# Gated DeltaNet in a one-core transformer layer: unit norms of queries and keys applied to the data, or carried as per-token columns

## The chip, the core and the metric

The kernel runs on one core of one Trainium2 chip. The metric is the device time of one execution in microseconds (us), lower is better. The core has five engines that run their own instruction streams and meet only through semaphores: TensorE (PE, matmuls and transposes), VectorE (DVE), ScalarE (ACT, activation functions), GpSimd (POOL) and SyncE (SP, which only issues DMAs here). All sums go to PSUM, eight banks of 128 partitions by 512 fp32 numbers, which this kernel addresses as `ps[:, bank, :]`.

## What is computed

One layer: a mixing stage of two parallel parts, then cross attention to a memory, then SwiGLU. Only the gated DeltaNet part (GDN, 4 heads of 128) is touched, in chunks of 64 tokens:

```python
q = l2norm(q) * GD ** -0.5          # GD = 128; l2norm(x) = x * rsqrt(sum(x*x) + EPS)
k = l2norm(k)
kb, vb = k * beta, v * beta
a_mat = strict_lower(kb @ k.T * gamma)
t_mat = inverse(I + a_mat)
u, w  = t_mat @ vb, t_mat @ (kb * exp(decay))
qk    = q @ k.T * gamma
# scan over chunks, state S:
v_new = u - w @ S
o     = (q * exp(decay)) @ S + qk @ v_new
S     = S * last + (k * exp(decay_last - decay)).T @ v_new
o     = o * rsqrt(mean(o*o) + EPS) * g_out * silu(z)
```

The other part of the mixing stage is an indexed sparse attention (DSA) that keeps the top 256 keys per query; its top-k rounds run on VectorE in the gaps of other work.

## The kernel before

Activations are kept transposed, channels on partitions and tokens along the row. Every projection is a product of a 128-column weight unit with all 1024 tokens, done by `up_pe` as 48 matmuls of 128x512 in three splits (lines 397 to 399). GpSimd splits each weight unit into two parts ahead of it (lines 716 and 718), SP loads three units ahead.

**The prologue.** A loop over `u` in 0..11 projects the GDN channels, and `QKV` receives them after the causal convolution and SiLU. Then a loop over `v` in 0..15 projects the output gate and the DSA queries, keys and values. ScalarE moves each result from PSUM to `cacc` (line 1450) and issues a DMA of it to DRAM (line 1454, `dsa_spill`); before the meeting at the end of the loop it waits for the last of these DMAs. In the same loop the unit norms are made: ScalarE squares unit `v-2` into `sqg` (line 1458); TensorE adds its columns into one row of bank 4 (line 964, steps `st0` to `st7`, behind the projections `v` = 3 to 10); ScalarE takes the root of the bank into `sdT` (step `sd`, line 1461), VectorE the reciprocal into `rsT` (step `rs`, line 1771). Behind the projections `v` = 12, 13, 14 and 15 TensorE spreads four rows of `rsT` over all partitions each time (line 976, steps `bc0` to `bc15`), and VectorE multiplies queries and keys in place (`unit_norms`, line 1760, steps `n0` to `n15`). Between all this VectorE runs `top_rounds(3)` for each `v` up to 13 (lines 1723 and 1727).

**The meeting.** After the prologue TensorE, ScalarE and VectorE drain and wait for each other (`meet`, lines 279 and 280), because the GDN buffers lie where the projections' inputs were.

**The GDN stage.** `gdn_order` sets the order on every engine. Tokens are taken in four blocks `b` of four double chunks. `prep(b, ...)` has the parts `in` (transpose keys and values, multiply by the columns `nbed`, `erem` and `beta`, lines 999, 1802, 1807), `gq` (products of keys and queries, decay differences, two exponentials on ScalarE into `gam`, lines 1475 and 1476), `mask` (VectorE line 1813 and 1815, then GpSimd lines 780 to 786), `decay`, `x0`, five levels `y`/`z` of a triangular inverse, and `w`. The scan goes over chunk pairs `c` in 0..15: `scan_v(c)` makes `vn` (`u - w S`), `scan_s(c)` updates the state `S` (VectorE line 1854) and evicts the output (ScalarE line 1537, step `ot`). `prep` of block b+1 is interleaved with the scan of block b; from c = 12 the first parts of the DSA take that room (`dsa`, table `DSA_PARTS`). These touch the change: at c = 12 `squares(5)` ends the sums of squares of the outputs of the first six token tiles in `ss` (line 1500). At c = 13 part `on` runs before `scan_s(13)`: ScalarE takes the root in `o_rms` (line 1507, step `sd0`), VectorE does what is left of the top-k rounds and then `scale_o` (lines 1861 and 1866, steps `r0`, `on00`, `on01`). After `scan_s(13)` part `sq` runs on ScalarE (squares of DSA keys, line 1520) and TensorE (their sums, line 1106), two buffers in turn, so that each engine waits for the other. Part `bc` (TensorE line 1115, VectorE line 1894) closes the stage at c = 15. Then come a second `o_rms`, a meeting, a second `scale_o`, and transposes (lines 1126, 1135).

## Time and profile before

| | |
|---|---|
| time, median of 3 runs | 1922.3 us (1920.91, 1922.30, 1923.11) |
| the profiled execution, its own time | 1923.81 us |
| its span between first and last instruction | 1922.1 us |
| TensorE busy / VectorE / GpSimd / ScalarE | 94% / 55% / 37% / 27% of the span |
| mean TensorE clock granted | 0.965 of full |
| prologue loop over `v` | ends at the meeting, 549 us |
| GDN stage with the first DSA parts | 549 to 802 us |

The profiled execution is 1.5 us above the median of the runs. A span is counted from the first instruction; all times in rows below are us from there. A row of the timeline is start, duration, engine, line, operation, output<-input, shapes, count, and in brackets how long the engine had been idle and what released it.

### The profile page before, as it was taken

What the parts mean: (1) busy time and instruction counts of PE and PEld (TensorE: products, weight loads), DVE (VectorE), ACT (ScalarE), POOL (GpSimd) and SP (SyncE); (2) the same over time, 40 slices, a digit from 0 to 9 for tenths busy, and PEclk for the clock granted to TensorE, in tenths of its full rate; (3) what the DMA queues carried; (4) which work ended last, traced back from release to release, by engine and by line L of the source; (5) the groups of instructions that cost most, each with busy time, mean ns of one, the idle gap of its engine ahead of it and who ended that gap; (6) DMA issues with size and microseconds to landing.
All of it is one profiled execution on the core that took longest, in us unless ns stands there. A gap on an engine that the chain in (4) does not pass through costs nothing.

```text
span 1922.1 us, 28223 instructions
## 1 busy us (share of the span) xinstructions
PE 1805.2 (94%) x11097; PEld 1452.5 (76%) x11097; DVE 1059.9 (55%) x1751; ACT 513.1 (27%) x1034; POOL 716.4 (37%) x444
## 2 busy tenths in 40 slices
PE   6999999999977777799999999999999999999999
PEld 5888788777766666356787777788888888888887
DVE  4299889999858778656656347222213221322133
ACT  5366531111111123266504654100110010001000
POOL 4322233333343331056345215434244334443431
PEclk9999999999988888789999999999999999999999
DMA  7221011222220003000221000111111111111112
GB/s 227 74 59 34 23 45 52 69 85 85 94 89 2 2 2 133 12 1 2 88 66 55 23 22 25 53 55 44 44 55 46 53 44 55 44 45 53 44 44 87
DMA packets 112032, 102.42 MB, mean 53 GB/s; under 512 B 5131, under 2 KB 99390, under 8 KB 111678
## 3 DMA queue, kind: packets, MB, share of 16 engines
q1 hardware_dynamic: 109630, 92.67, 15.7%
q10 hardware_dynamic: 2304, 8.39, 1.1%
q8 instruction: 68, 1.11, 0.2%
q14 instruction: 30, 0.25, 0.0%
HBM read 87.42 MB, written 13.63 MB: 53 GB/s over the span
## 4 chain that ended last, share of the span: by engine, by line
PE 76%; DVE 15%; issue 3%; ACT 3%; SPq 1%; POOL 1%; DMA 0%; DVEq 0%; ACTq 0%
PE ps L1317 8%; PE ps L1319 8%; PE ps L1318 8%; PE ps L425 6%; PE ps L426 6%; PE ps L427 6%; PE ps L397 4%; PE ps L398 4%; PE ps L399 4%; DVE top L1723 3%; DVE cacc L1738 2%; DVE score L1727 2%; PE ps L937 2%; PE ps L1148 2%; PE ps L1173 2%
## 5 line engine op out<-in xcount | busy, mean ns | idle before, releaser
L716 POOL TENSOR_TENSOR WS<-WR,zero 128x1024 fp32r<-128x1024 f32 (+1 forms) x119 | 227.9, 1915 | 896.1 <-PE ps L399 314.9
L718 POOL TENSOR_TENSOR WS<-WR,WS 128x1024 fp32r<-128x1024 f32 (+1 forms) x119 | 300.3, 2523 | 9.4
L1317 PE MATMUL ps<-HS,WS 128*128 128x512 f32 x704 | 274.7, 390 | 3.2 <-DVE HS L333 3.2
L1319 PE MATMUL ps<-HS,WS 128*128 128x512 f32 x704 | 274.3, 390 | 0.0
L1318 PE MATMUL ps<-HS,WS 128*128 128x512 f32 x704 | 274.3, 390 | 0.0
L444 DVE TENSOR_TENSOR X<-X,ps 128x512 f32<-128x512 f32 x272 | 184.7, 688 | 155.8 <-PE ps L427 155.8
L2023 DVE TENSOR_TENSOR prod<-sil,ps 128x512 f32<-128x512 f32 x44 | 30.3, 688 | 394.7 <-PE ps L1319 394.7
L397 PE MATMUL ps<-HS,WS 128*128 128x512 f32 (+2 forms) x592 | 228.6, 386 | 7.5 <-ACT raw L1428 3.9
L398 PE MATMUL ps<-HS,WS 128*128 128x512 f32 (+2 forms) x592 | 225.5, 381 | 0.0
L399 PE MATMUL ps<-HS,WS 128*128 128x512 f32 (+2 forms) x592 | 225.1, 380 | 0.0
L1727 DVE MATCH_REPLACE8 score<-top,score 128x1024 f32<-128x1024 f32 (+2 forms) x192 | 166.9, 878 | 0.0
L1723 DVE MAX8 top<-score 128x8 f32<-128x1024 f32 (+2 forms) x192 | 161.3, 882 | 0.0
L1317 PEld LDWEIGHTS ps<-HS,WS 128*128 128x128 f32 x704 | 132.4, 188 | 31.1 <-DVE HS L333 3.8
L1319 PEld LDWEIGHTS ps<-HS,WS 128*128 128x128 f32 x704 | 132.3, 188 | 27.6
L1318 PEld LDWEIGHTS ps<-HS,WS 128*128 128x128 f32 x704 | 132.3, 188 | 27.3
L397 PEld LDWEIGHTS ps<-HS,WS 128*128 128x128 f32 (+1 forms) x592 | 111.8, 189 | 38.4 <-issue 17.2
L426 PE MATMUL ps<-WS,AS 128*128 128x512 f32 x352 | 137.0, 389 | 0.0
L427 PE MATMUL ps<-WS,AS 128*128 128x512 f32 x352 | 136.9, 389 | 0.0
L425 PE MATMUL ps<-WS,AS 128*128 128x512 f32 x352 | 136.9, 389 | 0.0
L1643 ACT ACTIVATE sil<-ps 128x512 f32<-128x512 f32 x44 | 26.4, 599 | 395.0 <-PE ps L1319 395.0
L399 PEld LDWEIGHTS ps<-HS,WS 128*128 128x128 f32 (+1 forms) x592 | 111.7, 189 | 22.1
L398 PEld LDWEIGHTS ps<-HS,WS 128*128 128x128 f32 (+1 forms) x592 | 111.9, 189 | 20.8
(282 smaller groups left out, 2894.5 us busy)
## 6 DMA issues: line engine op xcount, KB each, us to landing
WR<-in_w_gu SPq DMA_DIRECT2D x44, 512.0 KB, 3.8
WR<-in_w_in SPq DMA_DIRECT2D x36, 512.0 KB, 3.7
WR<-in_w_down SPq DMA_DIRECT2D x22, 512.0 KB, 3.6
X<-in_x SPq DMA_DIRECT2D x8, 1024.0 KB, 7.7
dsa_spill<-cacc ACTq DMA_DIRECT2D x12, 512.0 KB, 2.6
KW<-in_w_xkv SPq DMA_DIRECT2D x8, 512.0 KB, 4.9
WR<-in_w_out SPq DMA_DIRECT2D x8, 512.0 KB, 3.5
out<-X SPq DMA_DIRECT2D x8, 512.0 KB, 2.6
```

What stands on the lines that cost most here:

```text
L397: pe.matmul(acc, lo, src[:, 0, k, c:c + w], start=(k == 0), stop=False)
L398: pe.matmul(acc, hi, src[:, 1, k, c:c + w], start=False, stop=False)
L399: mm = pe.matmul(acc, hi, src[:, 0, k, c:c + w], start=False, stop=(k == KT - 1))
L425: pe.matmul(acc, xlo, whi, start=(s == 0), stop=False)
L426: pe.matmul(acc, xhi, wlo, start=False, stop=False)
L427: mm = pe.matmul(acc, xhi, whi, start=False, stop=(s == 1))
L716: pool.tensor_tensor(hi, w, bc(zero1[:, 0:1], [P, cols]), ALU.add).then_inc(w_hi, 1)
L718: pool.tensor_tensor(lo, w, hi.bitcast(F32), ALU.subtract).then_inc(w_split, 1)
L1317: pe.matmul(ps[:, b0 + half, :], lo, HS[:, 0, k, c], start=(k == 0), stop=False)
L1318: pe.matmul(ps[:, b0 + half, :], hi, HS[:, 1, k, c], start=False, stop=False)
L1319: mm = pe.matmul(ps[:, b0 + half, :], hi, HS[:, 0, k, c], start=False, stop=(k == KT - 1))
L1723: dve.max(top8[:, 8 * k:8 * k + 8], score[:, EOFF[t]:EOFF[t + 1]]).then_inc(topk, 1)
```

## The change

The norms are no longer multiplied into queries and keys. With r = 1/(sum(k*k) + EPS) per token and head (column `rk2`), the key norm enters the products a second time only through `beta`: the strictly lower matrix and the decay term of w take `bk2` = `rk2` * beta, and the values take `bk` = sqrt(`rk2`) * beta. The state then holds the unscaled version, and the query norm drops out against the output norm except in its epsilon, which becomes a column `eps_q` per token.

What it does on each engine:

- TensorE: the 16 spreading matmuls behind `v` = 12 to 15 are gone (steps `bc`). Behind `v` = 11 stand four 128x128 transposes of the eight rows of sums (step `cols`).
- ScalarE: the root of a whole bank (`sd`) becomes a copy of it (`rows`); a root of 32 columns (`rk`) is added at `v` = 12. Both roots of `o_rms` now wait for a VectorE step (`e0`, `e1`) and no longer for ScalarE's own squares.
- VectorE: the reciprocal of a bank and the 16 multiplications of `unit_norms` are gone; seven operations on 32 columns (`columns`) come at `v` = 12; `mean_o` puts one small operation ahead of each root in `o_rms`, the first behind the last top-k rounds of c = 13, the second ahead of the meeting.
- GpSimd: multiplies by `bk2` where it had `beta`.

```diff
-        g0p = steps("g0_pe", ["sums"] + [f"st{u}" for u in range(8)] + [f"bc{e}" for e in range(16)])
+        g0p = steps("g0_pe", ["sums"] + [f"st{u}" for u in range(8)] + ["cols"])
...
@@ TensorE, loop over v
-                if v >= 12:
-                    g0d.wait(pe, "rs")
-                    g0a.wait(pe, "last")
-                    for e in range(4 * (v - 12), 4 * (v - 12) + 4):
-                        u, half = e // 2, e % 2
-                        if e >= 4:
-                            g0d.wait(pe, f"n{e - 4}")
-                        g, j = 2 * (u % 2) + half, u // 2
-                        mm = pe.matmul(ps[:, 4 + e % 4, :], bc(pick(g, j), [32, P]), rsT[32 * g:32 * g + 32, :],
-                                       start=True, stop=True)
-                        g0p.mark(mm, f"bc{e}")
+                if v == 11:
+                    g0a.wait(pe, "rows")
+                    for k in range(4):
+                        mm = pe.transpose(ps[:, 6, k * P:(k + 1) * P], sqg[:, k * P:(k + 1) * P], ident[:, :])
+                    g0p.mark(mm, "cols")
@@ ScalarE, loop over v
                 if v == 10:
                     g0p.wait(act, "st7")
-                    g0a.mark(act.activation(sdT[:, :], ps[:, 4, :], ACT.Sqrt, bias=eps_t[:, 0:1]), "sd")
+                    g0a.mark(act.activation(sqg[:, 0:BANK], ps[:, 4, :], ACT.Copy), "rows")
...
+                if v == 12:
+                    g0d.wait(act, "rk2")
+                    g0a.mark(act.activation(gtmp[:, 0:32], rk2[:, :], ACT.Sqrt), "rk")
@@ ScalarE, output norm
             def o_rms(i, t0, t1):
-                ta.wait(act, f"q{t1 - 1}")
-                ta.mark(act.activation(gtmp[:, 4 * t0:4 * t1], ss[:, 4 * t0:4 * t1], ACT.Sqrt, bias=eps_t[:, 0:1],
-                                       scale=1.0 / GD), f"sd{i}")
+                td.wait(act, f"e{i}")
+                ta.mark(act.activation(gtmp[:, 4 * t0:4 * t1], gtmp[:, 4 * t0:4 * t1], ACT.Sqrt), f"sd{i}")
@@ VectorE, loop over v
             for v in range(14):
                 top_rounds(3)
-                if v == 9:
-                    g0a.wait(dve, "sd")
-                    g0d.mark(dve.reciprocal(rsT[:, :], sdT[:, :]), "rs")
...
-                if v >= 11:
-                    unit_norms(4 * (v - 11))
-            unit_norms(12)
+                if v == 12:
+                    columns()
             meet(2, dve)
@@ VectorE, output norm
+            def mean_o(i, t0, t1):
+
+                ta.wait(dve, f"q{t1 - 1}")
+                td.mark(dve.scalar_tensor_tensor(gtmp[:, 4 * t0:4 * t1], ss[:, 4 * t0:4 * t1], 1.0 / GD,
+                                                 eps_q[:, 4 * t0:4 * t1], ALU.mult, ALU.add), f"e{i}")
+
...
                 elif part == "on":
                     top_rounds(len(PAIRS) * ROUNDS)
+                    mean_o(0, 0, T_ON)
                     scale_o(0, 0, T_ON)
...
             gdn_order(prep, scan_v, scan_s, dsa)
+            mean_o(1, T_ON, TT)
             meet(2, dve)
             scale_o(1, T_ON, TT)
```

The new function on VectorE, whose operations are all 32 columns wide:

```python
def columns():
    sums = ps[:, 6, :].rearrange("p (k g r) -> p g k r", k=4, g=4)
    of_k, of_q = (t[:, :].rearrange("p (g k r) -> p g k r", g=4, k=4) for t in (rk2, eps_q))
    g0p.wait(dve, "cols")
    g0d.mark(dve.tensor_scalar(of_k, sums[:, :, :, 2:4], EPS, None, ALU.add), "ek")
    g0d.wait(dve, "ek")
    g0d.mark(dve.reciprocal(rk2[:, :], rk2[:, :]), "rk2")
    g0d.mark(dve.tensor_scalar(of_q, sums[:, :, :, 0:2], EPS * GD, EPS * EPS * GD, ALU.mult, ALU.add), "eq")
    g0d.wait(dve, "rk2")
    g0d.mark(dve.tensor_tensor(bk2[:, :], rk2[:, :], beta[:, :], ALU.mult), "bk2")
    ...
```

The program lists below are in program order on one engine, with the semaphores that a row waits for in brackets; line numbers are each kernel's own.

ScalarE where the prologue ends and the first exponentials of the GDN stage stand, of the kernel before (`gdn_pe` is TensorE's count in this stage, `met` the meeting):

```order
L1450 ACTIVATE cacc<-ps 128x512 [waits spilled1,unit_done]
L1450 ACTIVATE cacc<-ps 128x512
L1454 DMA dsa_spill<-cacc 128x1024 [waits up_freed]
L1475 ACTIVATE gam<-ps 128x512 [waits spilled1,spilled0,gdn_pe,met]
L1476 ACTIVATE gam<-ps 128x512
```

The same place in the changed kernel:

```order
L1446 ACTIVATE cacc<-ps 128x512 [waits spilled1,unit_done]
L1446 ACTIVATE cacc<-ps 128x512
L1450 DMA dsa_spill<-cacc 128x1024 [waits up_freed]
L1474 ACT_TABLE_LOAD [waits spilled1,spilled0,gdn_pe]
L1474 ACTIVATE gam<-ps 128x512 [waits met]
L1475 ACTIVATE gam<-ps 128x512
```

A load of the exponential's table has moved here, behind the wait for `gdn_pe`: the root at `v` = 12 now stands between the prologue's last exponential and this one.

ScalarE at c = 13, of the kernel before (`gpost_act` is ScalarE's own count of squares):

```order
L1528 ACTIVATE vn<-ps 128x256 [waits scan_pe]
L1507 ACT_TABLE_LOAD
L1507 ACTIVATE gtmp<-ss,eps_t 128x24 [waits gpost_act]
L1537 ACTIVATE QKV<-ps 128x2x128 [waits scan_pe]
L1520 ACTIVATE sqh<-kD 128x512 [waits qk_in1]
L1520 ACTIVATE sqh<-kD 128x512
```

And in the changed kernel, where `gpost_dve` is VectorE's count:

```order
L1526 ACTIVATE vn<-ps 128x256 [waits scan_pe]
L1506 ACT_TABLE_LOAD
L1506 ACTIVATE gtmp<-gtmp 128x24 [waits gpost_dve]
L1535 ACTIVATE QKV<-ps 128x2x128 [waits scan_pe]
L1518 ACTIVATE sqh<-kD 128x512 [waits qk_in1]
L1518 ACTIVATE sqh<-kD 128x512
```

Nothing has changed place, but the root waits for another engine. VectorE at c = 13 in the changed kernel, from its last top-k round on, shows what that engine does first:

```order
L1721 MAX top_65<-score 128x8 [waits topk] x2
L1725 MATCH_REPLACE score<-top_65,score 128x768 [waits topk]
L1725 MATCH_REPLACE score<-top_65,score 128x640 [waits topk]
L1861 SCALAR_TENSOR_TENSOR gtmp<-ss,eps_q 128x24 [waits gpost_act]
L1867 RECIPROCAL gtmp<-gtmp 128x24 [waits gpost_act]
L1872 TENSOR_TENSOR QKV<-QKV,gtmp 128x1536 [waits gpost_dve]
L1872 TENSOR_TENSOR QKV<-QKV,gtmp 128x1536
L1854 TENSOR_TENSOR S<-Sl,ps 128x512 [waits scan_pool,scan_pe]
```

Line 1861 is `mean_o`, step `e0`; it is the only new row here, behind the rounds and ahead of the reciprocal.

## Rows read from the trace of the kernel before

**Rows 1.** The page: the chain that ended last, by engine
```profile
PE 76%; DVE 15%; issue 3%; ACT 3%; SPq 1%; POOL 1%; DMA 0%; DVEq 0%; ACTq 0%
```

**Rows 2.** Timeline of TensorE, behind projection v = 12
```profile
508.44 0.39 PE L399 MATMUL ps<-HS,WS 128*128 128x512 f32 x1
508.75 1.14 PE L976 MATMUL ps<-rsT,ident 32*128 32x512 f32 x8
509.82 0.50 PE L397 MATMUL ps<-HS,WS 128*128 128x512 f32 x1
510.16 0.40 PE L398 MATMUL ps<-HS,WS 128*128 128x512 f32 x1
```

**Rows 3.** Chain that ended last, around the meeting: start, duration, what
```profile
546.50 2.61 DMA dsa_spill<-cacc
549.24 0.72 PE ps L999 x4
```

**Rows 4.** Timeline of VectorE in the prologue
```profile
489.38 3.35 DVE L1771 RECIPROCAL rsT<-sdT 128x512 f32<-128x512 f32 x1 [8.11 <-ACT sdT L1461]
492.65 0.13 DVE L1773 SCALAR_TENSOR_TENSOR nbed<-gtmp,beta 128x32 f32<-128x32 f32 x1
...
546.43 2.48 DVE L1760 SCALAR_TENSOR_TENSOR QKV<-QKV,ps 128x512 f32<-128x512 f32 x4 [6.68 <-PE ps L976]
```

**Rows 5.** Timeline: ScalarE's first exponential in the GDN stage, a table load behind a wait
```profile
556.91 0.60 ACT L1475 ACTIVATE gam<-ps 128x512 f32<-128x512 f32 x1 [10.45 <-PE ps L1017]
...
816.62 1.28 ACT L1553 ACT_TABLE_LOAD   x1 [7.21 <-DVE sm L1917]
```

**Rows 6.** Timeline of VectorE, first masking
```profile
557.60 0.69 DVE L1813 TENSOR_TENSOR Am<-ps,gam 128x512 f32<-128x512 f32 x1 [3.86 <-PE ps L1017]
```

**Rows 7.** Timeline of ScalarE at c = 13
```profile
759.88 1.28 ACT L1507 ACT_TABLE_LOAD   x1
761.17 0.32 ACT L1507 ACTIVATE gtmp<-ss,eps_t 128x24 f32<-128x24 f32 x1
762.07 0.38 ACT L1537 ACTIVATE QKV<-ps 128x256 f32<-128x256 f32 x1 [0.58 <-PE ps L1095]
762.35 1.14 ACT L1520 ACTIVATE sqh<-kD 128x512 f32<-128x512 f32 x2
```

**Rows 8.** Chain that ended last at c = 13, the first two of eight squares and sums
```profile
763.02 1.06 PE ps L1106 x2
...
764.11 0.64 ACT sqh L1520
...
764.79 1.06 PE ps L1106 x2
```

**Rows 9.** Timeline of VectorE at c = 13
```profile
764.78 0.30 DVE L1861 RECIPROCAL gtmp<-gtmp 128x24 f32<-128x24 f32 x1
...
768.46 0.68 DVE L1854 TENSOR_TENSOR S<-Sl,ps 128x512 f32<-128x512 f32 x1
```

**Rows 10.** Timeline of TensorE, the next product that reads the state
```profile
770.40 0.66 PE L1077 MATMUL ps<-S,wTt 128*64 128x128 f32 x8
```

**Rows 11.** Timeline at the second meeting
```profile
799.67 2.73 DVE L1894 SCALAR_TENSOR_TENSOR qD<-qD,cols_t,ps 128x512 f32<-128x512 f32 x4 [0.18 <-PE ps L1115]
...
802.49 6.28 PE L1126 MATMUL ps<-ident,vraw 128*128 128x128 f32 x32 [0.89 <-DVEq L279]
```

**Rows 12.** Windows of 2 us: length, busy PE PEld DVE ACT POOL, clock, DMA share, GB/s
```profile
756.00:758.00 2.00, 0.00 (x0) 0.00 (x0) 2.00 (x4) 0.00 (x0) 0.00 (x0) 0.98 1.04 420
758.00:760.00 2.00, 1.69 (x16) 1.57 (x16) 2.00 (x5) 0.51 (x2) 1.04 (x1) 0.50 1.03 422
...
762.00:764.00 2.00, 1.00 (x6) 0.28 (x4) 2.00 (x5) 1.42 (x3) 0.00 (x0) 1.00 1.02 408
```

**Rows 13.** Groups by shape, 480 to 800 us: busy us, mean ns, idle before
```profile
L1106 PE MATMUL ps<-sqh,blkw 128*32 128x512 f32 x32 | 12.5, 605 | 3.9 <-ACT sqh L1520 3.9
L1115 PE MATMUL ps<-rsH,ident 32*64 32x512 f32 x62 | 11.3, 1080 | 4.8 <-DVE rsH L1889 3.0 <-DVE qD L1894 0.9 <-DVE kD L1894 0.9
```

More of the change, by code:

```diff
@@ L131, in build_layer @@
         erem = small("erem", 32)
+        bk = small("bk", 32)
+        bk2 = small("bk2", 32)
+        rk2 = small("rk2", 32)
+        eps_q = small("eps_q", 32)
         lastb = small("lastb", 64)
@@ L164, in build_layer @@
         sqg = at("sqg", [P, SEQ], 203.5)
-        sdT = at("sdT", [P, BANK], 186)
-        rsT = at("rsT", [P, BANK], 188)
         kdec = at("kdec", [P, 2, 8 * P], 56)
@@ L476, in build_layer @@
         LV = range(1, 6)
-        g0p = steps("g0_pe", ["sums"] + [f"st{u}" for u in range(8)] + [f"bc{e}" for e in range(16)])
+        g0p = steps("g0_pe", ["sums"] + [f"st{u}" for u in range(8)] + ["cols"])
         g0a = steps("g0_act", ["beta", "abs", "exp", "ln", "ea"] + [f"sq{u}" for u in range(8)]
-                    + ["sd", "ed", "erem", "last"])
-        g0d = steps("g0_dve", ["z", "max", "sp", "g", "rs", "nbed"] + [f"n{e}" for e in range(16)])
+                    + ["rows", "ed", "erem", "last", "rk"])
+        g0d = steps("g0_dve", ["z", "max", "sp", "g", "ek", "rk2", "eq", "bk2", "nbed", "bk"])
         gp = steps("gdn_pe", ["k0", "k1", "v0", "v1", "GQ", "diff", "db0", "db1", "x0"]
@@ L490, in build_layer @@
         T_ON = 6
-        td = steps("gpost_dve", ["r0"] + [f"on0{h}" for h in range(2)] + ["r1"] + [f"on1{h}" for h in range(2)]
+        td = steps("gpost_dve", ["e0", "r0"] + [f"on0{h}" for h in range(2)] + ["e1", "r1"] + [f"on1{h}" for h in range(2)]
                    + [f"y{i}" for i in range(TT)])
@@ L1754, in _ @@
                 top_rounds(2)
-            def unit_norms(e0):
-                for e in range(e0, e0 + 4):
-                    u, x = e // 2, unit_of(e // 2, 8 * (e % 2), 8 * (e % 2) + 8)
-                    g0p.wait(dve, f"bc{e}")
-                    g0d.mark(dve.scalar_tensor_tensor(x, x, GD ** -0.5 if u < 4 else 1.0,
-                                                      by_chunks(ps[:, 4 + e % 4, :]), ALU.mult, ALU.mult), f"n{e}")
+            def columns():
[8 more added lines that the diff above has]
+                g0d.mark(dve.tensor_tensor(bk2[:, :], rk2[:, :], beta[:, :], ALU.mult), "bk2")
+                g0a.wait(dve, "ed")
+                g0d.wait(dve, "bk2")
+                g0d.mark(dve.scalar_tensor_tensor(nbed[:, :], gtmp[:, 96:128], -1.0, bk2[:, :], ALU.mult, ALU.mult), "nbed")
+                g0a.wait(dve, "rk")
+                g0d.mark(dve.tensor_tensor(bk[:, :], gtmp[:, 0:32], beta[:, :], ALU.mult), "bk")
             dve.wait_ge(consts, 2)
```

11 lines of the change are left out of this document (4 added, 7 removed).

## The prediction

> **What bounds the kernel now.** I read the page's chain first: TensorE holds 76% of it [rows 1]. So an edit counts where it makes TensorE wait or takes work out of its row, and I then followed the chain in order of time through the only two places that the diff touches, the prologue's tail (480 to 560 us) and the mixing scan (750 to 803 us), with the timeline of each engine beside it.
>
> In the prologue TensorE runs without a gap. The reader is to see in [rows 2] that the spreading group, eight short matmuls, stands between weight matmuls that start 0.23 us apart elsewhere, and pushes the next ones back. At its end the path leaves TensorE: the last projection is evicted, its DMA is issued at 546.50 and takes 2.61 us, and the transposes behind the meeting start at 549.24 [rows 3]. VectorE's last four multiplications run from 546.43 for 2.48 us, to 548.91 [rows 4]: they lie beside that DMA and end 0.2 us before it. This is the first thing to know about the change: most of the VectorE work that it removes is already hidden.
>
> In the GDN stage the path goes engine by engine. The first exponential starts when TensorE's decay differences are there, after 10.45 us of idleness [rows 5], and VectorE's mask follows it at 557.60, 0.09 us after that exponential ends [rows 6]. At c = 13 ScalarE and TensorE hand each other squares and sums in turn [rows 7, 8], while VectorE works through its top-k rounds up to 764.78 and reaches the state update at 768.46 [rows 9]; TensorE reads the state at 770.40 [rows 10]. There VectorE has 1.3 us in hand (768.46 + 0.68 = 769.14 against 770.40), ScalarE has nothing in hand.
>
> **The change part by part.**
>
> *Spreading matmuls, removed.* The weight matmuls start 0.23 us apart where nothing stands between them (48 of them in the 11 us of a projection). Without the group the two matmuls after the one at 508.44 would start at 508.67 and 508.90. The second starts at 510.16 [rows 2], so a group costs 1.26 us. Four groups are removed, behind v = 12, 13, 14, 15. The fourth stands behind the last projection, where the path already runs over eviction and DMA, and counts nothing. Three count: -3.8 us. This pulls the last projection, its eviction and its DMA forward alike, so the meeting comes 3.8 us earlier.
>
> *Four transposes of the sums, added* behind v = 11, where nothing hides them. Four 128x128 transposes take 0.72 us behind the meeting [rows 3], which is the lower bound; a whole spreading group with its return to the weight matmuls cost 1.26 us [rows 2], the upper. It is the same kind of work as the first and is followed by the same return as the second, but at a full clock where the first ran at a mixed one. I take 0.75 us.
>
> *VectorE in the prologue.* Gone are a reciprocal of 3.35 us with a wait of 8.11 us ahead of it and four times 2.48 us [rows 4]; seven operations on 32 columns come in, each near the 0.13 us of [rows 4], some with a hop to ScalarE: 1.5 us at most. VectorE would reach the meeting more than 20 us before the others. Nothing is queued there that could use it, since the number of top-k rounds at each place is fixed. Value 0. The cover is large: only if VectorE were late by those 20 us would these operations show.
>
> *ScalarE in the prologue.* The root of a bank becomes a copy, and a root of 32 columns comes at v = 12. That root waits for VectorE's `rk2` behind the rounds of v = 12; ScalarE has only one eviction per projection of about 12 us to do and gets there long before the next. Value 0 in the prologue.
>
> *A table load at the first exponential, added.* The root at v = 12 leaves the root's table in place, and the program list shows the load of the exponential's table behind the wait for TensorE. What a load behind a wait does can be seen later in this trace: at 816.62 it begins only when the wait of 7.21 us has ended, and its exponential starts 1.28 us later [rows 5]. The 10.45 us of idleness ahead of the first exponential thus don't hide it. VectorE waits for this exponential [rows 6], and GpSimd for VectorE; nothing there has slack. +1.28 us; the bounds are 0 (if the load ran during the wait) and 1.28. For the price of a switch the Trainium skill, page "ScalarE: Activation LUTs", section "What ACT_TABLE_LOAD costs", gives about 1283 ns for the load and about 1380 ns more for a drain. The load rows here agree with the first figure; none shows the second, and by the page's total this term would be an estimated 2.66 us and the sum 1.4 us higher.
>
> *The root of c = 13, which now waits for VectorE.* This is the dearest edit. Before, ScalarE took the root at 761.17 and was ready for the output's eviction when TensorE delivered it, at 762.07, and for the first squares at 762.35 [rows 7]. Now the root waits for `e0`, which VectorE executes behind its last rounds, at the place of the reciprocal of 764.78 [rows 9]. `e0` lasts about 0.13 us [rows 4], a hop some 0.05 us, the root 0.32 us of which about 0.25 us pass before the next instruction starts [rows 7]. So the eviction starts near 764.78 + 0.13 + 0.05 + 0.25 = 765.2 in place of 762.07: +3.1 us. Queued behind the waiting root are that eviction and the eight squares, and TensorE waits for each pair of squares [rows 8]. I find no slack behind it: squares, sums, scan c = 14, squares again and the DSA's root follow each other on these two engines until 782 us. VectorE itself gets its reciprocal 0.5 us later and the state update near 769.0 in place of 768.46, which is early for a TensorE that now reads it at 773.5. The bounds: +3.1 if no slack is there, and 0 only if the squares' exchange were not on the path, which [rows 8] contradict.
>
> *The second root*, ahead of the second meeting. VectorE is last there: its last multiplications end at 802.40 and TensorE goes on at 802.49 [rows 11]. Now `e1` (0.13), a hop, a root (0.3 as in [rows 7]) and a hop come between: +0.5 us, bounds 0.4 and 0.6.
>
> *Sum without the clock:* -3.8 + 0.75 + 1.28 + 3.1 + 0.5 = +1.8 us.
>
> *The clock.* TensorE's granted clock had gone from full to half (2.4 to 1.2 GHz) around 758 us, after a window of 2 us in which it had executed nothing, and was back at full in 762 to 764 [rows 12]. The new wait leaves TensorE idle from about 762.0 to 766.1, over 4 us, just ahead of the exchange of squares and sums. I expect these to begin at half clock. A matmul of 512 columns takes 605 ns in the one clock and 1080 ns in the group that ran at half [rows 13]; the 1.06 us that ScalarE waits for in a pair [rows 8] would become 1.9, +0.83 us for each pair. One or two pairs until the clock returns: +0.8 to +1.7 us, I take 1.2. None would be the lower bound, all eight pairs the upper, which is a rival below.
>
> Total: +3.0 us. The profiled execution has 1923.81 us for a span of 1922.1; its sum is then 1926.8. It lies 1.5 us above the median of the runs, so on the median the forecast is 1925.3, and as the small terms are more likely over- than under-counted I say 1925.0 us. That is no difference by the measure used here: 0.2%, 3.8 us, is about what a measurement of this kernel can tell from no change.
>
> **The rivals.**
>
> *The clock stays down (slower).* Place: the exchange at c = 13 and c = 14. If TensorE stays at half clock through both, eight pairs cost 8 x 0.83 = 6.6 us in place of 1.2, and the total is 3.0 - 1.2 + 6.6 = +8.4: 1930.7 us. For it: the group of line 1115 ran at half clock throughout, though it kept the engine busy [rows 13]. Against it: a few us of work after 758 brought the clock back [rows 12]. It decides from five pairs on (1.8 + 5 x 0.83 = 5.9 us, surely beyond 3.8); three pairs already reach 4.3. The Trainium skill, page "TensorE: Matmul & The Clock Gate", section "HAM oscillation — how this bites in real kernels", describes this: bursts with waits between them fall back to the half clock each time and start cold. [rows 12] agree for the fall.
>
> *The wait at c = 13 is covered.* If something else already held that exchange, the sum is -3.8 + 0.75 + 1.28 + 0.5 = -1.3: 1921.0 us. For it speaks only that VectorE is busy throughout; against it [rows 7, 8].
>
> *The switch costs twice.* A second stretch like the load itself, 1.28 us [rows 5], gives 3.0 + 1.3 = +4.3: 1926.6 us. This is where the page on ScalarE would put it. Against it: in [rows 5] the exponential follows the load at once, and ScalarE is empty at this place.
>
> *The removed work counts fully (faster).* All four groups, the last multiplications' 2.5 us, and both new waits covered: -5.0 - 0.2 + 0.75 + 0.5 = -4.0, or 1918.3 us. Only the 0.2 us between 548.91 and the DMA's end are to be won on VectorE, not 2.5, and two waits would have to vanish.
>
> **How the numbers follow.** My own case (+1.8 and a clock that costs 0 to 2.5 us, 1923 to 1927) 0.62; the covered wait 0.13; the clock stays down 0.13; the double switch 0.03; all counts 0.03; the remaining 0.06 for shifts of the clock elsewhere, either way. In my case about one in five lies above 1926.1, the limit of slower: 0.12. Slower: 0.12 + 0.13 + 0.02 + 0.02 = 0.29. Faster (below 1918.5): 0.05. Same: 0.66. The range that leaves out no more than two in ten goes from 1920.8, just below the covered wait, to 1930, just below a clock that stays down throughout.
>
> **What would show it.** In the changed trace: no matmul of 32x512 behind v = 12 to 15, the weight matmuls 0.23 us apart there, and one group of four transposes behind v = 11 of under 1.3 us; the first transposes behind the meeting near 546.2 us and again released by ScalarE's side, not VectorE's; VectorE idle for some 20 us before them; a table load on ScalarE after the decay differences and the mask 1.28 us later in relation to them. At c = 13 (about 1.8 us earlier on the clock of the trace, since -3.05 + 1.28 have passed) ScalarE's root starts right behind `e0`, and between TensorE's output product and its first sum of squares lie 4 us in place of 1.0. The windows there would show half clock. The prediction is wrong if the load sits inside the idle time, if TensorE's first sum comes as early as before, or if the clock holds or stays down.

## The result, and the profile after

| | changed kernel | kernel before |
|---|---|---|
| time, median | 1923.75 us (1921.24 to 1927.22, 20 runs) | 1918.14 us (1914.55 to 1924.25, 20 runs on the same chip) |
| ratio | 1.0030, 95% interval 1.0022 to 1.0039 | |
| profiled execution, its span | 1923.59 us, 1921.9 us | 1923.81 us, 1922.1 us |

The medians are 5.6 us apart; by the ratio the change costs 5.8 us (4.2 to 7.5), 0.3%. The time is inside the predicted range, and the difference is beyond the 0.2% that bounds "no difference". The two profiled executions are equally long, but the traced one of before lies 5.7 us above the median of its kernel here. So the two spans say little. What can be compared is the length of a stage, from one instruction's start to another's.

The page of the changed kernel, TensorE's totals and the chain by engine:

```profile
PE 1797.6 (94%) x11069; PEld 1450.6 (75%) x11069; DVE 1045.3 (54%) x1741; ACT 514.4 (27%) x1036; POOL 715.4 (37%) x444
...
PE 76%; DVE 16%; issue 3%; ACT 2%; SPq 1%; POOL 1%; DMA 1%; DVEq 0%; ACTq 0%
```

The shares of the chain are those of [rows 1] to within one point. A change of some us has to be sought in place. TensorE, the four transposes among the weight matmuls behind v = 11, the first transposes behind the meeting, the sums of squares at c = 13, the spreading at c = 15 and the transposes behind the second meeting:

```profile
496.21 0.39 PE L401 MATMUL ps<-HS,WS 128*128 128x512 f32 x1
496.44 0.60 PE L973 MATMUL ps<-ident,sqg 128*128 128x128 f32 x4
496.80 0.48 PE L399 MATMUL ps<-HS,WS 128*128 128x512 f32 x1
...
544.50 3.49 PE L995 MATMUL ps<-ident,QKV 128*128 128x128 f32 x16 [3.89 <-ACTq L281]
...
758.57 0.65 PE L1091 MATMUL ps<-vn,QKm 64*64 64x128 f32 x8
764.53 2.44 PE L1102 MATMUL ps<-sqh,blkw 128*32 128x512 f32 x4 [5.31 <-ACT sqh L1518]
767.17 2.43 PE L1102 MATMUL ps<-sqh,blkw 128*32 128x512 f32 x4 [0.20 <-ACT sqh L1518]
769.80 1.56 PE L1102 MATMUL ps<-sqh,blkw 128*32 128x512 f32 x4 [0.20 <-ACT sqh L1518]
...
789.00 1.12 PE L1111 MATMUL ps<-rsH,ident 32*64 32x512 f32 x16 [2.99 <-DVE rsH L1896]
...
805.15 6.90 PE L1122 MATMUL ps<-ident,vraw 128*128 128x128 f32 x32 [1.19 <-ACTq L281]
```

ScalarE: the table loads at v = 12, at the first exponential and at c = 13, with what follows each:

```profile
509.48 1.28 ACT L1463 ACT_TABLE_LOAD   x1 [0.39 <-ACT cacc L1446]
...
552.34 1.28 ACT L1474 ACT_TABLE_LOAD   x1 [10.61 <-PE ps L1013]
553.64 0.60 ACT L1474 ACTIVATE gam<-ps 128x512 f32<-128x512 f32 x1
...
757.89 1.28 ACT L1506 ACT_TABLE_LOAD   x1
763.47 0.22 ACT L1506 ACTIVATE gtmp<-gtmp 128x24 f32<-128x24 f32 x1 [4.30 <-DVE gtmp L1861]
763.60 0.37 ACT L1535 ACTIVATE QKV<-ps 128x256 f32<-128x256 f32 x1
```

VectorE: its first work behind the meeting, the first mask, the state update of c = 12 with the first of the rounds behind it, and the two steps `e0` and `e1`:

```profile
545.73 0.69 DVE L1802 TENSOR_TENSOR nkbd<-ps,nbed 128x512 f32<-128x512 f32 x1 [22.86 <-PE ps L995]
...
554.32 0.69 DVE L1813 TENSOR_TENSOR Am<-ps,gam 128x512 f32<-128x512 f32 x1 [4.92 <-issue]
...
756.05 0.67 DVE L1854 TENSOR_TENSOR S<-Sl,ps 128x512 f32<-128x512 f32 x1
756.65 1.68 DVE L1721 MAX8 top<-score 128x8 f32<-128x768 f32 x2
...
763.26 0.17 DVE L1861 SCALAR_TENSOR_TENSOR gtmp<-ss,eps_q 128x24 f32<-128x24 f32 x1
...
804.66 0.16 DVE L1861 SCALAR_TENSOR_TENSOR gtmp<-ss,eps_q 128x8 f32<-128x8 f32 x1
```

The chain that ended last, at c = 13. It goes through VectorE's rounds (lines 1721 and 1725) and `e0` to ScalarE's root, and only then to TensorE:

```profile
761.62 1.72 DVE score L1725 x2
763.34 0.10 DVE gtmp L1861
763.45 0.02 issue
763.47 0.22 ACT gtmp L1506
763.69 0.27 ACT QKV L1535
763.96 0.53 ACT sqh L1518
...
764.53 1.93 PE ps L1102 x3
```

Windows of 2 us, columns as in [rows 12]. TensorE does nothing from 760 to 764 and then works at half clock until some point between 768 and 770:

```profile
760.00:762.00 2.00, 0.00 (x0) 0.00 (x0) 2.00 (x5) 0.00 (x0) 0.00 (x0) 1.00 1.02 408
762.00:764.00 2.00, 0.00 (x0) 0.00 (x0) 1.71 (x5) 0.53 (x3) 0.00 (x0) 0.68 1.03 412
764.00:766.00 2.00, 1.47 (x4) 0.36 (x4) 1.97 (x3) 1.00 (x2) 0.00 (x0) 0.50 0.71 281
...
768.00:770.00 2.00, 1.80 (x5) 0.14 (x2) 1.90 (x5) 0.88 (x2) 1.04 (x1) 0.62 0.00 0
770.00:772.00 2.00, 1.80 (x5) 0.28 (x4) 1.90 (x4) 1.38 (x3) 0.00 (x0) 1.00 0.00 0
```

The stages that the change touches, each the difference of two start times in the traces, in us. The last column is an experiment below whose program is the old one from the first mask on:

| from, to | before | after | difference | before_root_v12 |
|---|---|---|---|---|
| eviction of v = 11, of v = 12 | 10.88 | 11.37 | +0.49 | 10.88 |
| eviction of v = 12, of v = 15 | 36.52 | 32.64 | -3.88 | 36.52 |
| meeting, first mask | 8.36 | 9.82 | +1.46 | 9.82 |
| state update of c = 12, first square `sqh` | 4.78 | 7.81 | +3.03 | 3.61 |
| first square, reciprocal `rsH` | 20.00 | 21.74 | +1.74 | 20.01 |
| `rsH`, first product on `kD` | 5.43 | 4.53 | -0.90 | 5.42 |
| that product, second meeting | 14.71 | 15.02 | +0.31 | 14.39 |
| second meeting, first product of `qD` and `kD` | 12.80 | 13.14 | +0.34 | 12.99 |

The pair of traces gives +2.6 us. That the two executions are equally long all the same has its reason outside the rows: from the first mask to the state update of c = 12 the trace of after is 1.76 us longer, but it is 1.34 us shorter ahead of the eviction of v = 11 and 2.86 us shorter behind the second meeting (the last row's +0.34 included). The fourteen traces spread over 495.5 to 498.5 us in the first of these two and over 1115.6 to 1119.6 us in the second, where the trace of before is the longest.

The fourth row hides something. In the traced execution of before the scan of c = 13 ran at half clock ([rows 12], 758 to 760; its group in [rows 10] takes 0.66 us, and that of c = 13 took 1.12). In before_root_v12 the same instructions ran at full clock. The group in before, then in before_root_v12:

```profile
758.31 1.12 PE L1077 MATMUL ps<-S,wTt 128*64 128x128 f32 x8 [2.38 <-DVE S L1854]
```

```profile
757.77 0.66 PE L1077 MATMUL ps<-S,wTt 128*64 128x128 f32 x8 [1.21 <-DVE S L1856]
```

There the stage takes 3.61 us in place of 4.78. Set right by these 1.17 us, the sum of the rows is +3.8 us. The table below goes by the whole stretch from the state update of c = 12 to the second meeting: 43.43 us in before_root_v12, 44.92 in before, 49.10 in after. Against it the change costs 49.10 - 43.43 = 5.67 us behind c = 12, and -3.39 + 1.46 + 5.67 + 0.34 = +4.1 us in all. The 0.3 us between the two sums come from the seventh row (14.39 against 14.71), which no edit of before_root_v12 touches, so the reference can be 0.3 us too short and every sum that uses it 0.3 us too high.

### The profile page after: what moved, and what is told of

Same layout as the page of the kernel before. It is cut to its first block, busy times and chain, and to the rows that moved or that the text cites. A ratio compares the mean times of both kernels' runs of the same rounds, so it can differ in the third digit from the quotient of the medians.

```text
span 1921.9 us, 28156 instructions
## 1 busy us (share of the span) xinstructions
PE 1797.6 (94%) x11069; PEld 1450.6 (75%) x11069; DVE 1045.3 (54%) x1741; ACT 514.4 (27%) x1036; POOL 715.4 (37%) x444
## 4 chain that ended last, share of the span: by engine, by line
PE 76%; DVE 16%; issue 3%; ACT 2%; SPq 1%; POOL 1%; DMA 1%; DVEq 0%; ACTq 0%
PE ps L1313 8%; PE ps L1315 8%; PE ps L1314 8%; PE ps L427 6%; PE ps L429 6%; PE ps L428 6%; PE ps L399 4%; PE ps L400 4%; PE ps L401 4%; DVE top L1721 4%; DVE score L1725 3%; DVE cacc L1736 2%; PE ps L939 2%; PE ps L1144 2%; PE ps L1169 2%
```

## The experiments

Twelve kernels. "Stages" is the sum of the same differences, the stretch behind c = 12 taken against 43.43 us; it is left empty where rounds were moved across these stages. "Measured" is the ratio less 1, times the median of the kernel before on the same chip, with its 95% interval.

| kernel | ratio | measured, us | stages, us |
|---|---|---|---|
| the change | 1.0030 | +5.8 (4.2 to 7.5) | +4.1 |
| e0_first | 1.0016 | +3.1 (1.2 to 4.8) | +4.4 |
| exp_loaded | 1.0003 | +0.6 (-1.7 to 3.1) | +2.6 |
| three_mended | 1.0001 | +0.2 (-2.1 to 2.7) | +2.5 |
| before_root_waits | 1.0018 | +3.5 (1.2 to 5.8) | +6.1 |
| e0_in_c12 | 0.9993 | -1.3 (-3.5 to 0.8) | -1.4 |
| all_mended | 0.9990 | -1.9 (-4.6 to 0.8) | -3.3 |
| filled_wait | 1.0035 | +6.7 (4.4 to 9.0) | +5.2 |
| last_group_back | 1.0028 | +5.4 (3.1 to 7.7) | +4.4 |
| two_groups_back | 1.0055 | +10.6 (7.5 to 13.8), 4 runs | +6.5 |
| before_root_v12 | 1.0022 | +4.2 (2.3 to 5.9) | +1.7 |
| before_rounds_forward | 0.9993 | -1.3 (-3.6 to 1.0) | |
| rounds_forward | 0.9978 | -4.2 (-6.5 to -1.9) | |

**e0_first.** Meant to put `e0` ahead of the last rounds.

```diff
                 elif part == "on":
-                    top_rounds(len(PAIRS) * ROUNDS)
                     mean_o(0, 0, T_ON)
+                    top_rounds(len(PAIRS) * ROUNDS)
                     scale_o(0, 0, T_ON)
```

> The changed kernel with one edit: at c = 13 VectorE makes e0 ahead of its last two top-k rounds in place of behind them. My theory (the root that waits for VectorE holds up ScalarE's squares by 3 us and lets TensorE's clock fall): the first square starts under 4 us after VectorE's state update of c = 12 instead of 7.8, TensorE's wait ahead of its first sum goes from 5.3 us back to about 1 us, the clock stays at full in the exchange, and the kernel is 4.0 to 5.0 us faster than the changed one, about level with the kernel before (ratio 0.999 to 1.001). Rival (the exchange has slack or something else holds it): the same wait appears elsewhere, and the kernel stays 5 to 6 us slower than before (ratio 1.003).

It changed nothing: when part `on` of c = 13 comes, no round is left, and this call is empty. The two rounds that `e0` stands behind belong to the second part `top`, behind the state update of c = 12. The program is that of the changed kernel in the same order, and the run is a repeat of it. `sqh` came 7.81 us behind the state update, as before, and the time was +3.1 us, where the first measurement gave +5.8. So the change costs between 3 and 6 us, by two measurements whose intervals overlap from 4.2 to 4.8.

**exp_loaded.** An exponential of two numbers behind the root at v = 12 brings the table back there.

```diff
                     g0a.mark(act.activation(gtmp[:, 0:32], rk2[:, :], ACT.Sqrt), "rk")
+                    act.activation(gtmp[:, 32:34], eps_t[:, 0:2], ACT.Exp)
```

> The changed kernel with a small exponential of two columns behind the root at v = 12, so that the exponential's table is back in place before the meeting. My theory: no table load at the first exponential of the GDN stage, mask 1.3 us earlier in relation to the decay differences, kernel 1.3 us faster than the changed one (ratio to before about 1.0023). A rival says that the longer wait also costs clock in block 0 (decay broadcasts 3.5 us in place of 2.0): then 2 to 3 us faster (ratio 1.0015 to 1.002). A third: the load was hidden, nothing changes (1.003).

ScalarE's timeline: the second load stands in the prologue's idle time, and the first exponential of the GDN stage has none ahead of it.

```profile
512.84 1.28 ACT L1464 ACT_TABLE_LOAD   x1
...
554.01 0.60 ACT L1475 ACTIVATE gam<-ps 128x512 f32<-128x512 f32 x1 [10.46 <-PE ps L1013]
```

From the meeting to the first mask it is 8.36 us, as before the change. By this pair the load cost 1.46 us, of which 1.28 are its own duration. The rest is no price of the load: the idle time ahead, 10.61 us in the changed kernel and 10.46 here, is 10.45 to 10.63 us over the traces without a load there as well. Over the seven traces with a load the stage takes 9.79 us on average, over the seven without one 8.43, a difference of 1.36 us. A second stretch of 1.28 us is thus ruled out. So is the 2.66 us by the Trainium skill, page "ScalarE: Activation LUTs", section "What ACT_TABLE_LOAD costs": the load agrees with it and the drain does not show. The median is 2.7 us under that of e0_first, measured with it, where 1.5 us was due by the stage. The two intervals (1.2 to 4.8 and -1.7 to 3.1) overlap, so the totals don't resolve it.

**three_mended.** exp_loaded, the same empty edit at c = 13, and `e1` ahead of the last multiplications of part `bc`.

```diff
                     for e in range(e0, e1):
                         u, src, half = half_unit(e)
+                        if e == 12:
+                            mean_o(1, T_ON, TT)
                         d0p.wait(dve, f"bc{e}")
...
             gdn_order(prep, scan_v, scan_s, dsa)
-            mean_o(1, T_ON, TT)
             meet(2, dve)
```

> The changed kernel with both edits (e0 ahead of the last rounds, table loaded early) and with e1 made between the DSA multiplications of c = 15, ahead of the last four, in place of after them. My theory: what remains is the gain in the prologue, 3.4 us of TensorE time less than before; the kernel is 2.5 to 3.8 us faster than the kernel before (ratio 0.998 to 0.9987). Rival (part of the 5.6 us lies outside these three places, for instance in the clock of later stages): ratio 0.9995 to 1.001.

Only two of three were mended. The wait at c = 13 was as long as in the changed kernel (7.80 us). The second meeting came 14.72 us behind the first product on `kD`, in place of 15.02: the second root cost 0.30 us.

**before_root_waits.** The kernel before, with only the roots of the output norm made to wait for VectorE. Left out below: `mean_o` itself, `eps_q` filled with a constant, and the call ahead of the second meeting.

```diff
             def o_rms(i, t0, t1):
-                ta.wait(act, f"q{t1 - 1}")
-                ta.mark(act.activation(gtmp[:, 4 * t0:4 * t1], ss[:, 4 * t0:4 * t1], ACT.Sqrt, bias=eps_t[:, 0:1],
-                                       scale=1.0 / GD), f"sd{i}")
+                td.wait(act, f"e{i}")
+                ta.mark(act.activation(gtmp[:, 4 * t0:4 * t1], gtmp[:, 4 * t0:4 * t1], ACT.Sqrt), f"sd{i}")
...
                     top_rounds(len(PAIRS) * ROUNDS)
+                    mean_o(0, 0, T_ON)
                     scale_o(0, 0, T_ON)
```

> The kernel before with one part of the change alone: both roots of the output norm wait for a small VectorE operation (behind the last rounds at c = 13, ahead of the second meeting), which adds a constant epsilon. Norms of queries and keys are as before. My theory: +3.1 us at c = 13, +0.9 to 1.8 us of half clock in the squares and sums, +0.3 at the meeting: 4.3 to 5.2 us slower than before (ratio 1.0022 to 1.0027). Rival (the change's loss is made elsewhere): under 1.5 us slower (below 1.0008).

The old kernel, with nothing else of the change, shows the whole loss behind c = 12: 7.81 us to the first square, half clock in the exchange, 49.12 us to the second meeting, and a slower total (+3.5 us, where the stages say +6.1). Its window:

```profile
764.00:766.00 2.00, 1.68 (x4) 0.36 (x4) 2.00 (x2) 0.79 (x2) 0.00 (x0) 0.50 0.69 272
```

This settles which edit makes the changed kernel slow at c = 13.

**e0_in_c12.** The changed kernel with `e0` ahead of those two rounds, where they really are, and no longer in part `on`.

```diff
-        DSA_PARTS = {0: ("top", 0, 0), 1: ("top", 0, 0), 2: ("on", 0, 0), 3: ("sq", 0, 8), 4: ("sq", 8, 16),
+        DSA_PARTS = {0: ("top", 0, 0), 1: ("top", 1, 0), 2: ("on", 0, 0), 3: ("sq", 0, 8), 4: ("sq", 8, 16),
...
                 if part == "top":
+                    if e0:
+                        mean_o(0, 0, T_ON)
                     top_rounds(2)
```

> The changed kernel with one edit: VectorE makes e0 at c = 12, directly behind its state update and ahead of the last two top-k rounds (the first attempt, e0_first, put it ahead of an empty call at c = 13 and gave the same program as the changed kernel). My theory: from the state update of c = 12 to the first square 4.8 to 5.0 us as in the kernel before, where the changed kernel has 7.8; no half clock in the exchange of squares and sums (20.0 us from first square to the DSA reciprocal, in place of 21.7); in all 4.0 to 5.0 us faster than the changed kernel (ratio to before 0.9975 to 1.0005, since this kernel's two repeats so far gave 1.003 and 1.0016). Rival: the exchange starts early, but the time is lost again before the second meeting, and the sum from state update to second meeting stays near 49 us.

ScalarE's timeline, then TensorE's:

```profile
757.91 1.28 ACT L1506 ACT_TABLE_LOAD   x1
759.21 0.22 ACT L1506 ACTIVATE gtmp<-gtmp 128x24 f32<-128x24 f32 x1
```

```profile
760.27 1.56 PE L1102 MATMUL ps<-sqh,blkw 128*32 128x512 f32 x4 [1.02 <-ACT sqh L1518]
```

The root follows its table load at once, at 759.21, where in the changed kernel it came at 763.47 behind the same load at the same time (757.89). So the wait is 4.3 us long. The first sum waits 1.02 us and runs at full clock, and the first square comes 3.52 us behind the state update, earlier than the 4.8 to 5.0 that were expected from the disturbed trace of before. From the state update to the second meeting it is 43.77 us in place of 49.10. One small operation, two rounds earlier, gives 5.3 us back. The total is below the kernel before, but not by more than its interval.

**all_mended.** e0_in_c12, exp_loaded and the earlier `e1` in one kernel, with the lines shown for the three.

> The changed kernel with e0 at c = 12, the exponential's table loaded at v = 12 and e1 made ahead of the last four DSA multiplications. My theory: only the prologue's gain is left, 3.4 us against the kernel before, and the three stages (meeting to mask, state update of c = 12 to second meeting) last as in the kernel before; ratio 0.9975 to 0.999. Rival: wander of the clock in blocks 1 to 3 takes it back, which would show as a stretch from first mask to state update of c = 12 of over 202 us, and a ratio of 0.9995 or more.

3.59 us to the first square, 8.55 us from the meeting to the mask, 43.05 us to the second meeting: every wait that the change made is gone. By the stages the saving of the spreading matmuls is what remains, -3.3 us. The measurement, -1.9 (-4.6 to 0.8), agrees with that but doesn't show it to be a gain.

**filled_wait.** The changed kernel with nine matmuls that nobody reads in TensorE's wait at c = 13, to keep it busy.

```diff
             def dsa(part, e0, e1):
+                if part == "sq" and e0 == 0:
+                    for _ in range(9):
+                        pe.matmul(ps[:, 2, :], ident[:, :], negdist[:, 0:BANK], start=True, stop=True)
```

> The changed kernel with nine idle matmuls of 128x512 on the identity in bank 2, which TensorE executes ahead of its first sum of squares, while it waits for ScalarE; their result is not read. This takes the clock apart from the wait. My theory: the wait stays (7.8 us from state update to first square), but the clock is at full when the sums begin, and first square to DSA reciprocal takes 20.0 us in place of 21.7; 1.7 us faster than the changed kernel if the filling ends in time, some tenths less if it runs over. Rival (the slow pairs have another cause, such as the DMA beside them): still 21.7.

TensorE's timeline, then a window:

```profile
758.79 7.99 PE L1099 MATMUL ps<-negdist,ident 128*128 128x512 f32 x18
766.71 1.05 PE L1105 MATMUL ps<-sqh,blkw 128*32 128x512 f32 x4
768.48 1.57 PE L1105 MATMUL ps<-sqh,blkw 128*32 128x512 f32 x4 [0.71 <-ACT sqh L1521]
```

```profile
764.00:766.00 2.00, 2.00 (x6) 0.95 (x5) 2.00 (x2) 0.64 (x2) 0.00 (x0) 1.00 0.52 207
```

The nine took 7.99 us, longer than the wait, and held the first sum back by 2.5 us (11.02 us behind the state update in place of 8.48), so the 1.7 us that were expected off the total can't show. The stage behind them does. With the clock kept at full the pairs are 1.76 us apart again, not 2.64, and from the first sum to `rsH` it is 19.33 us, as in the kernel before (21.07 in the changed one). The transfers beside the exchange are no rival: in this run they had ended when the sums began, but the kernel before made its first pairs in 1.56 us beside 408 GB/s, and the changed kernel's second slow pair ran beside 12 GB/s. So the slow pairs come from the clock, and the clock fell while TensorE stood still.

**last_group_back.** The changed kernel with the fourth spreading group behind v = 15, and four multiplications on VectorE behind it (their results are not used; here each waits for the one ahead of it).

```diff
+                if v == 15:
+                    g0a.wait(pe, "last")
+                    g0d.wait(pe, "bk")
+                    for e in range(12, 16):
...
@@ VectorE, ahead of the meeting
+            for e in range(4):
+                dve.wait_ge(back_pe, e + 1)
+                if e:
+                    dve.wait_ge(back_dve, e)
+                dve.tensor_tensor(sqg[:, BANK:SEQ], QKV[:, 6, 0:BANK], ps[:, 4 + e, :], ALU.mult).then_inc(back_dve, 1)
             meet(2, dve)
```

> The changed kernel with the last of the four spreading groups behind v = 15 put back, followed by four VectorE multiplications of 128x512 as before; they read the copied sums and write an unused half of a buffer. The prediction costs these at nothing, since they lie beside the last eviction and its DMA. My theory: first transposes behind the meeting 3.8 to 3.9 us after the start of the last eviction, as without them; no difference to the changed kernel. Rival (they were on the path and their removal was part of the gain): this stretch grows by 1 us or more.

```profile
542.85 3.06 DVE L1792 TENSOR_TENSOR sqg<-QKV,ps 128x512 f32<-128x512 f32 x4 [18.83 <-PE ps L982]
```

Chained, the multiplications take 3.06 us in place of the 2.48 of [rows 4] and end at 545.91, and the meeting comes 4.22 us behind the last eviction in place of 3.86. That cost 0.36 us. In the kernel before, where four unchained multiplications stood there, and in the changed one, where none do, it is 3.86 and 3.85 us. The work that was removed there was hidden, with 0.2 us or so to spare ([rows 3, 4]).

**two_groups_back.** The changed kernel with the spreading groups behind v = 13 and 14 put back on TensorE alone.

```diff
+                if v in (13, 14):
+                    g0a.wait(pe, "last")
+                    g0d.wait(pe, "bk")
+                    for e in range(4 * (v - 12), 4 * (v - 12) + 4):
...
```

> The changed kernel with two of the three spreading groups that stood between projections (behind v = 13 and v = 14) put back on TensorE, their result not used. Theory: 1.29 us each, so from the eviction of v = 12 to that of v = 15 35.2 us in place of 32.6, and the meeting 2.6 us later; ratio to before about 1.004. Rival (small matmuls are partly hidden between the others): under 1.5 us.

From the eviction of v = 12 to that of v = 15 it is 35.22 us, against 32.64 and 36.52: 1.29 us for each group, twice, and for the third that is missing 1.30. So the saving is real and additive, 3.88 us for three. The total came out 4 us worse than the stages say, from four runs; why is not known.

**before_root_v12.** The kernel before, with a root of two numbers at v = 12, so that only the table switch moves.

```diff
+                if v == 12:
+                    act.activation(gtmp[:, 0:2], eps_t[:, 0:2], ACT.Sqrt)
```

> The kernel before with a root of two columns on ScalarE at v = 12, so that the first exponential of the GDN stage needs a table load again; nothing else is changed. Theory: meeting to first mask 9.7 to 9.8 us in place of 8.36, that is one load of 1.28 us and up to 0.15 more; ratio 1.0007. Rival (a switch costs about 2.7 us with its drain): 11.0 us, ratio 1.0014.

9.82 us from the meeting to the first mask, in place of 8.36: +1.46 us again, on the other kernel (here too the idle time ahead of the first exponential was longer, 10.62 us in place of 10.45). The total says +4.2 (2.3 to 5.9), more than one load can explain; nothing else in its stages is longer, so this stays unexplained.

**rounds_forward.** all_mended, and the last six top-k rounds ahead of the first meeting, in the 20 us that VectorE now has there.

```diff
                 if v == 12:
                     columns()
+            top_rounds(6)
             meet(2, dve)
```

> The kernel all_mended with six more top-k rounds on VectorE ahead of the first meeting, where it is idle for 23 us since the change; the four rounds of c = 12 and the last two inside block 3 fall away, since their number is fixed in all. Theory: VectorE is on the path at c = 12 (the chain of both kernels runs through its rounds from about 746 to 757 us), so at least the two rounds ahead of the state update, 6.6 us, and most of the two in block 3, 3 to 6 us, come off: 8 to 12 us faster than all_mended, ratio to the kernel before 0.993 to 0.995. Rival (TensorE and ScalarE hold this stage without VectorE, or the clock takes it back): under 4 us, ratio 0.997 or more.

The rounds were on the chain at c = 12 and are gone from it. Another wait stands in their place (the chain that ended last):

```profile
745.18 2.05 PE ps L1051 x32
747.23 0.02 issue
747.25 8.92 DMA kD<-dsa_spill
756.16 0.02 issue
756.19 0.64 ACT sqh L1519
```

The DSA keys are fetched from DRAM only once block 3's `w` has released their place, and 8.92 us pass until the squares can start. From the first mask to the second meeting it is 243.99 us here against 242.03 in all_mended, so nothing is won in this stretch. The expected gain of 8 to 12 us did not come. In total this version is the only one that beats the kernel before beyond its interval, at 0.9978 (0.9966 to 0.9990); that it beats all_mended is not shown, since the intervals overlap.

**before_rounds_forward.** The kernel before, with two rounds each in two gaps of the prologue, as the rival to "the gain needs the change".

```diff
                 if v == 9:
+                    top_rounds(2)
                     g0a.wait(dve, "sd")
...
+            top_rounds(2)
             unit_norms(12)
```

> The kernel before with four more top-k rounds in VectorE's two idle stretches of the prologue: two ahead of its wait for the root behind v = 9 (8.1 us idle), two ahead of its wait for the last spread norms (6.7 us idle). It says how much of the gain of rounds_forward needs the change. Theory: the four rounds of c = 12 go, of which two are on the path: 6 to 9 us faster than before, ratio 0.995 to 0.997, so that the change adds only the remaining third. Rival (no gain without the room that the change made): ratio 0.999 or more.

The same DMA of 8.9 us stands in its chain, and the time is that of the kernel before within its interval, where 6 to 9 us were expected. In this kernel the rounds moved forward were worth nothing measurable. Whether they would be with an earlier transfer wasn't tried.

## Why the prediction was right and wrong

**Right: the range, the direction and the mechanism.** The sum said +3.0 us, the measurement says slower, and each added wait stands where it was forecast: the load behind TensorE's differences, the root behind VectorE's rounds, half clock in the exchange, the second root at the meeting. That 1925.0 us comes within 1.3 us of the measured 1923.75 is luck in part. The median of before that it starts from, 1922.3 us from three runs, is 1918.14 us over twenty, while the forecast difference, +3.0, is 2.8 us smaller than the measured one.

**Wrong: "no difference" (0.66).** The measured +5.8 us (4.2 to 7.5) lies beyond the bound of 3.8. The term that was too small is that of the root at c = 13, +3.1. It was read off the pair of times 762.07 and 765.2, and as a difference of the two traces it came out nearly so (3.03). But the 762.07 belonged to an execution whose scan of c = 13 ran at half clock, 1.2 us late; I had [rows 12] in hand and used it only for what follows. Against a scan at full clock the stage grows by 4.20 us (7.81 against 3.61), and against e0_in_c12 the root is 4.3 us late. That alone takes the sum of the stages to the bound (+3.8 to +4.1). The rest of the way to +5.8 lies in no stage of the table and stays open, and the repeat of the same program gave +3.1 (1.2 to 4.8).

**The terms.** Spreading matmuls: predicted -3.8, measured -3.88. Transposes: 0.75, measured 0.49, below both of my bounds (0.72 and 1.26). Bounding by a row at a mixed clock was the error, since at full clock four of them push the next weight matmul back by 0.36 us. Table load: 1.28, measured 1.46 by the pair and 1.36 by the averages of seven traces each; the load itself took 1.28. Second root: 0.5, measured 0.31. Clock: 1.2, measured 1.74 for two pairs, at the upper end of 0.8 to 1.7. Not foreseen at all was -0.90: the first spreading group behind `rsH` ran at full clock, 16 matmuls in 1.12 us in place of 2.01 (in the kernel before the clock was granted at 0.81 in the 2 us ahead of it and at 0.50 in it; here it was 1.00 until 790). The seven kernels in which TensorE stood still while the root waited all show 4.53 to 4.55 us from `rsH` to the product on `kD`, six of the others 5.34 to 5.43 (among them rounds_forward, whose first pairs were slow too) and all_mended 4.85. Why is not shown.

**Where `e0` stands.** I took the last rounds to stand at c = 13, here and in the description of the change. They belong to part `top` of c = 12, behind the state update. This didn't touch the time of `e0` in the sum, but it made the first experiment an empty one.

**VectorE in the prologue, 0:** right. The engine now idles 22.86 us up to its first work behind the meeting, ends nothing earlier, and last_group_back shows the cover. **The fourth group, 0:** right.

**The rivals.** *The clock stays down*: half right on the mechanism, wrong on the length; two pairs of eight ran slow, and filled_wait ties them to TensorE's standstill. The section "HAM oscillation — how this bites in real kernels" that I named from the Trainium skill (page "TensorE: Matmul & The Clock Gate") fits that fall and restart, but the clock came back in the middle of a run of bursts, between 768 and 770. *The wait is covered*: refuted by before_root_waits. *The switch costs twice*: refuted by exp_loaded. *All counts*: refuted by the change itself and by before_root_waits, which show the new wait uncovered.

**What stays open.** Of the eleven kernels that have a sum of stages, seven sums lie inside the measured interval and two (the change, before_root_waits) 0.1 and 0.3 us outside it. Those of two_groups_back and before_root_v12 are too small by at least 1.0 and 0.6 us, and the reference of 43.43 us is a single trace; with 43.75 in its place (that of before less its late scan) each sum is 0.3 us lower, and no count changes but that of before_root_waits, which comes to the edge of its interval. From the first mask to the state update of c = 12, where no edit acts, the traces give 198.6 to 204.5 us, and exp_loaded and three_mended, alike up to there, 203.91 and 200.10. Nine traces with the change's columns average 201.9, three with the old norms 199.6. The difference lies between the masks of block 1 and block 3, 107.9 against 105.7 on average. Whether the change makes that stretch longer on average or these are draws is not settled by twelve traces.

## What to carry to other kernels

When an operation moves to another engine, its price is the queue of that engine at that place, not its own duration: 0.17 us of VectorE behind two top-k rounds made ScalarE wait 4.3 us and TensorE lose its clock, and with the table load that was more than the rewrite had saved; two rounds earlier it was nearly free. Before taking a start time of the old trace as the point to count from, check the granted clock of the windows ahead of it, because a disturbed stage lends its loss to the sum. Work that was removed beside a DMA and a meeting gave nothing here, and when other work was put into the gap, a late transfer of 8.9 us took the place of the rounds on the chain.

## What the runs showed of the hardware

- Stage lengths repeat to 0.01 us between different kernels (36.52 and 32.64 us in every trace of their kind, 679.97 to 679.99 us from the first to the last product `AS` of the SwiGLU in all fourteen), while whole executions of one kernel spread over 10 us (1914.55 to 1924.25). Part of it sits where the granted clock changes: from the mask of block 1 to that of block 3 the traces give 103.10 to 109.41 us for the same work. The mean clock between 610 and 700 us was 0.91 in all_mended (103.10 us), 0.89 in before (104.79), 0.85 in three_mended (106.13) and 0.82 in after (109.39).
- After 5.3 us without work TensorE had half its clock and kept it for two pairs of sums (2.44 and 2.43 us in place of 1.56); with 1.0 us of idleness in the same place it kept the full clock. The length of a gap alone doesn't tell: ahead of the scan of c = 13 a gap of 2.38 us in the trace of before was followed by a window at 0.50, one of 2.60 us in that of after by one at 1.00.
- An fp32 matmul of 128 rows on 128x512 is two records and takes 0.89 us at full clock (7.99 us for nine), nearly four times the 0.23 us between the weight matmuls of the projections.
- A table load behind a wait for another engine lengthened its stage by 1.36 us on average (9.79 against 8.43 us, seven traces each), of which the load is 1.28. At c = 13 the load ran ahead of the root's own wait (757.89, the root at 763.47), so that there only the operand was late.
